# Attention with plain transpositions, shares scaled by ScalarE, and values projected by features

### What does this kernel compute?

```python
def context_attention(q, k, v, sink):
    ...
    s = jnp.einsum('bqhgd,bkhd->bhgqk', qg, k).astype(jnp.float32) * (HEAD_DIM ** -0.5)
    s = jnp.concatenate([s, sink_column(sink, s.shape)], axis=-1)
    p = jax.nn.softmax(s, axis=-1)[..., :-1].astype(v.dtype)
    return jnp.einsum('bhgqk,bkhd->bqhgd', p, v).reshape(b, lc, Q_DIM)

def windowed_attention(q, k, v, kc, vc, sink):
    ...
    s_loc = jnp.where(valid[None, :, None, None], s_loc, -jnp.inf)
    logits = jnp.concatenate([s_loc, s_ctx, sink_column(sink, s_loc.shape)], axis=-1)
    p = jax.nn.softmax(logits, axis=-1).astype(v.dtype)
    n_loc = 3 * ATT_BLOCK
    o = (jnp.einsum('bnhgqk,bnkhd->bnqhgd', p[..., :n_loc], vb)
         + jnp.einsum('bnhgqc,bchd->bnqhgd', p[..., n_loc:n_loc + lc], vc))
    return o.reshape(b, L, Q_DIM)
```

### What does the change do?

The products that turn the shares against a diagonal matrix become plain transpositions, and ScalarE multiplies the shares by the reciprocals in place ahead of them. VectorE's reciprocal moves ahead of the next maximum. The mask is added by an fp32r product (copies of the identity and the mask are made once). The values are projected like the keys, features on the partitions, copied to SBUF and turned by four transpositions in the middle of the third pair of projections. The weighted values of the latent steps alternate between the two heads (two column halves of the array); those of the context steps take both blocks of queries in one product.

```diff
@@ -187,7 +187,8 @@
         V = take(TB, P)
         SS = [take(2, T), take(2, L)]
         PTS = [take(2, T), take(2, L)]
-        DIA = take(2, 2, P)
+        MASKR, IDENTR = take_r("mask_r", LB, P), take_r("ident_r", P)
+        VT = PTS[0][:, 0, :]
         ROW = SS[0]
         ropec = take(NROPE)
         cosT, sinT = ropec[:, 0:L], ropec[:, L:2 * L]
@@ -291,6 +292,7 @@
         rot_ready, rope_done, kk_ready = sem("rot_ready"), sem("rope_done"), sem("kk_ready")
         sc_ready, sc_used, nm_ready, exp_ready, pn_ready = (sem(n) for n in
                                                             ("sc_ready", "sc_used", "nm_ready", "exp_ready", "pn_ready"))
+        rec_ready, vt_ready, v_done, mask_ready = (sem(n) for n in ("rec_ready", "vt_ready", "v_done", "mask_ready"))
         pt_ready, pt_copied, pv_ready, att_out = (sem(n) for n in ("pt_ready", "pt_copied", "pv_ready", "att_out"))
         abo_added, dn_added, so_added = sem("abo_added"), sem("dn_added"), sem("so_added")
         gate_done, ff_done = sem("gate_done"), sem("ff_done")
@@ -563,14 +565,23 @@
             last.then_inc(tile_done, 1)
             rotate(0, 6, 1, 0)
             rotate(1, 7, 2, 0)
-            for b in range(TB):
-                cols = slice(b * P, (b + 1) * P)
-                for k in range(KD):
-                    last = product(psum[:, 3, cols], HTH[:, k, cols], HTL[:, k, cols], DWH[1][:, k, P:2 * P],
-                                   DWL[1][:, k, P:2 * P], k == 0, k == KD - 1)
+            for k in range(KD):
+                last = product(psum[:, 3, :], DWH[1][:, k, P:2 * P], DWL[1][:, k, P:2 * P], HTH[:, k, :], HTL[:, k, :],
+                               k == 0, k == KD - 1)
             last.then_inc(tile_done, 1)
             rotate(-1, 6, 3, 1)
-            project(2, 0, [4, 5], T, (None, None))
+            pe.wait_ge(lo_done, 3)
+            for t in range(2):
+                for k in range(KD):
+                    last = product(psum[:, 4 + t, :], DWH[0][:, k, t * P:(t + 1) * P], DWL[0][:, k, t * P:(t + 1) * P],
+                                   HTH[:, k, :], HTL[:, k, :], k == 0, k == KD - 1)
+                last.then_inc(tile_done, 1)
+                if t == 0:
+                    pe.wait_ge(qkv_done, 4)
+                    pe.wait_ge(rope_done, 2)
+                    for b in range(TB):
+                        last = pe.transpose(psum[:, 7, b * P:(b + 1) * P], VT[:, b * P:(b + 1) * P], ident)
+                    last.then_inc(vt_ready, 1)
 
             def conv_rows(c):
 
@@ -600,7 +611,7 @@
                         pe.matmul(psum[:, 2 + h, :], Q[h * HD:h * HD + HD, 2 * g + j, i * P:(i + 1) * P],
                                   KK[h * HD:h * HD + HD, g, :], start=True, stop=False)
                     for h in range(2):
-                        last = pe.matmul(psum[:, 2 + h, (1 - i) * P:(2 - i) * P], ident, smask[:, i, :],
+                        last = pe.matmul(psum[:, 2 + h, (1 - i) * P:(2 - i) * P], IDENTR[:, :], MASKR[:, i, :],
                                          start=False, stop=True)
                 else:
                     for b in range(2):
@@ -620,7 +631,7 @@
                     for kb in range(nb):
                         dst = psum[:, 5 + h, kb * P:(kb + 1) * P] if c == 0 else \
                             psum[:, 5, (2 * h + kb) * P:(2 * h + kb + 1) * P]
-                        last = pe.matmul(dst, SS[c][:, h, kb * P:(kb + 1) * P], DIA[:, c, h, :], start=True, stop=True)
+                        last = pe.transpose(dst, SS[c][:, h, kb * P:(kb + 1) * P], ident)
                 last.then_inc(pt_ready, 1)
 
             def weighted_values(p):
@@ -629,16 +640,21 @@
                 pe.wait_ge(pt_copied, p + 1)
                 if p:
                     pe.wait_ge(att_lo, p)
-                nb = LB if c else TB
-                for h in range(2):
-                    lo, qb = (i * HD, LB + h) if c else (h * HD, i)
-                    for kb in range(nb):
-                        last = pe.matmul(psum[lo:lo + HD, 7, qb * P:(qb + 1) * P],
-                                         V[:, TB - nb + kb, g * HD:(g + 1) * HD], PTS[c][:, h, kb * P:(kb + 1) * P],
-                                         start=kb == 0, stop=kb == nb - 1)
+                if c == 0:
+                    for kb in range(TB):
+                        for h in range(2):
+                            last = pe.matmul(psum[h * HD:(h + 1) * HD, 7, i * P:(i + 1) * P], V[:, kb, g * HD:(g + 1) * HD],
+                                             PTS[0][:, h, kb * P:(kb + 1) * P], start=kb == 0, stop=kb == TB - 1)
+                else:
+                    for kb in range(LB):
+                        last = pe.matmul(psum[i * HD:(i + 1) * HD, 7, L:T].rearrange("p (b q) -> p b q", b=2),
+                                         V[:, LB + kb, g * HD:(g + 1) * HD], PTS[1][:, :, kb * P:(kb + 1) * P],
+                                         start=kb == 0, stop=kb == LB - 1)
                 last.then_inc(pv_ready, 1)
 
+            pe.wait_ge(v_done, 1)
             rotate(2, 7, 5, 2)
+            pe.wait_ge(mask_ready, 1)
             c = 0
             for p in range(18):
                 if p == 2:
@@ -1115,10 +1131,13 @@
             for tile in range(6):
                 act.wait_ge(tile_done, tile + 1)
                 if tile in (2, 3):
-                    dst = KK[:, 0, :] if tile == 2 else V.rearrange("p b d -> p (b d)")
+                    dst = KK[:, 0, :] if tile == 2 else VT
                 else:
                     dst = Q[:, tile if tile < 2 else tile - 2, :]
                 act.activation(dst, psum[:, tile, :], ACT.Copy).then_inc(qkv_done, 1)
+                if tile == 4:
+                    act.wait_ge(vt_ready, 1)
+                    act.activation(V.rearrange("p b d -> p (b d)"), psum[:, 7, :], ACT.Copy).then_inc(v_done, 1)
                 if tile % 2:
                     ahead(tile // 2)
 
@@ -1143,6 +1162,12 @@
                     else:
                         act.activation(PTS[1].rearrange("p a b -> p (a b)"), psum[:, 5, :], ACT.Copy)\
                            .then_inc(pt_copied, 1)
+                if 1 <= p < 17:
+                    c = (p - 1) % 2
+                    act.wait_ge(rec_ready, p)
+                    for h in range(2):
+                        last = act.activation(SS[c][:, h, :], SS[c][:, h, :], ACT.Copy, scale=att_s[:, c, 6, h:h + 1])
+                    last.then_inc(pn_ready, 1)
                 if p < 16:
                     act.wait_ge(nm_ready, p + 1)
                     c = p % 2
@@ -1568,11 +1593,7 @@
                 c = p % 2
                 dve.wait_ge(exp_ready, p + 1)
                 st.step(dve.tensor_tensor(att_s[:, c, 5, :], att_s[:, c, 3, :], att_s[:, c, 4, :], ALU.add))
-                st.step(dve.reciprocal(att_s[:, c, 6, :], att_s[:, c, 5, :]))
-                if p >= 2:
-                    dve.wait_ge(pt_ready, p - 1)
-                dve.tensor_tensor(DIA[:, c, :, :], ident.unsqueeze(1).broadcast_to([P, 2, P]),
-                                  att_s[:, c, 6, :].unsqueeze(2).broadcast_to([P, 2, P]), ALU.mult).then_inc(pn_ready, 1)
+                dve.reciprocal(att_s[:, c, 6, :], att_s[:, c, 5, :]).then_inc(rec_ready, 1)
 
             def values_low(p):
 
@@ -1605,6 +1626,8 @@
             dot_rows(7)
             ahead(0)
             dve.wait_ge(rope_in, 16)
+            st.inc(dve.tensor_copy(IDENTR[:, :], ident))
+            dve.tensor_copy(MASKR[:, :, :], smask).then_inc(mask_ready, 1)
             rope(0, 0, 6)
             rope(1, 1, 7)
             dot_rows(3)
@@ -1620,10 +1643,10 @@
             for p in range(20):
                 if 3 <= p < 19:
                     values_low(p - 3)
+                if 1 <= p < 17:
+                    shares(p - 1)
                 if p < 16:
                     maximum(p)
-                if 1 <= p < 17:
-                    shares(p - 1)
                 if p < 2:
                     rope(2 + p, 3 + p, 7 - p)
                 for tile in FILL_DONE[p]:
```

### What does the profiler show before the change?

The page is one execution under the profiler, slowest core; times in us unless marked ns, Lnnn a source line. Parts: engine busy times, 40 slices in busy tenths (PEclk is TensorE's granted clock), DMA queues, the critical chain, the costliest instruction groups (busy, mean ns, idle before and its releaser), DMA issues.

```text
span 2139.1 us, 26278 instructions
## 1 busy us (share of the span) xinstructions
PE 2034.1 (95%) x10068; PEld 1676.1 (78%) x10068; DVE 1504.5 (70%) x1520; ACT 1113.2 (52%) x1107; POOL 95.7 (4%) x133
## 2 busy tenths in 40 slices
PE   5999999999897999788899999999999999999997
PEld 3877778888786988667797888888888888888886
DVE  4767557643455355655548889898988989798985
ACT  3343242222123424434337777777777767777774
POOL 0000001000110000143000000000000000000000
PEclk9999989999998889999989999999999999999998
DMA  9422326532563422300057999999999999999992
GB/s 336 149 88 97 130 79 196 186 98 88 197 224 122 155 66 79 117 2 1 20 198 272 377 358 367 339 358 367 359 365 337 364 369 364 347 350 366 364 366 96
DMA packets 245246, 487.47 MB, mean 228 GB/s; under 512 B 9104, under 2 KB 86032, under 8 KB 245008
## 3 DMA queue, kind: packets, MB, share of 16 engines
q1 hardware_dynamic: 233616, 443.97, 58.4%
q0 software_dynamic: 11520, 41.95, 5.7%
HBM read 484.84 MB, written 1.05 MB: 227 GB/s over the span
## 4 chain that ended last, share of the span: by engine, by line
PE 89%; DVE 5%; ACT 4%; issue 2%; DMA 1%; SPq 0%; DVEq 0%; ACTq 0%
PE psum L476 26%; PE psum L477 25%; PE psum L478 25%; PE psum L768 1%; PE psum L955 1%; PE psum L455 1%; PE psum L623 1%; PE psum L781 1%; PE psum L636 1%; ACT psum L1245 1%; ACT dense_hi L1092 1%; PE psum L925 1%; ACT buffer L1077 1%; DMA buffer<-xT 1%; PE psum L939 1%
## 5 line engine op out<-in xcount | busy, mean ns | idle before, releaser
L1980 DVE TENSOR_TENSOR weight_lo<-buffer,weight_hi 128x2048 fp32r<-128x2048 f32 x336 | 767.9, 2290 | 116.1 <-ACT weight_hi L1322 115.0
L1322 ACT ACTIVATE weight_hi<-buffer 128x2048 fp32r<-128x2048 f32 x336 | 644.3, 1920 | 250.3 <-PE psum L478 250.3
L1454 DVE TENSOR_TENSOR dense_lo<-buffer,dense_hi 128x2048 fp32r<-128x2048 f32 x76 | 174.9, 2301 | 274.7 <-ACT dense_hi L1092 273.9
L476 PE MATMUL psum<-weight_hi,slots_hi 128*128 128x512 f32 x896 | 354.5, 396 | 1.8 <-issue 1.1
L478 PE MATMUL psum<-weight_hi,slots_lo 128*128 128x512 f32 x896 | 349.6, 390 | 0.0
L477 PE MATMUL psum<-weight_lo,slots_hi 128*128 128x512 f32 x896 | 348.8, 389 | 0.0
L476 PE MATMUL psum<-h_hi,dense_hi 128*128 128x512 f32 (+1 forms) x808 | 308.7, 382 | 20.2 <-DVE h_lo L1426 18.1
L477 PE MATMUL psum<-h_lo,dense_hi 128*128 128x512 f32 (+1 forms) x808 | 306.4, 379 | 0.0
L478 PE MATMUL psum<-h_hi,dense_lo 128*128 128x512 f32 (+1 forms) x808 | 304.7, 377 | 0.0
L1092 ACT ACTIVATE dense_hi<-buffer 128x2048 fp32r<-128x2048 f32 x76 | 145.3, 1911 | 282.5 <-PE psum L478 282.5
L476 PEld LDWEIGHTS psum<-h_hi,dense_hi 128*128 128x128 f32 x808 | 156.1, 193 | 55.0 <-issue 21.0
(11 more groups left out here) (261 smaller groups left out, 2418.0 us busy)
## 6 DMA issues: line engine op xcount, KB each, us to landing
buffer<-moe_w_gate SPq DMA_DIRECT2D x112, 1024.0 KB, 7.0
buffer<-moe_w_up SPq DMA_DIRECT2D x112, 1024.0 KB, 7.2
buffer<-moe_w_down SPq DMA_DIRECT2D x112, 1024.0 KB, 7.2
buffer<-ada_rows POOLq DMA_DIRECT2D x80, 512.0 KB, 4.7
buffer<-ssd_w_in SPq DMA_DIRECT2D x20, 1024.0 KB, 5.2
buffer<-ffn_w_gate SPq DMA_DIRECT2D x11, 1024.0 KB, 5.5
buffer<-ffn_w_up SPq DMA_DIRECT2D x11, 1024.0 KB, 5.2
buffer<-ab_w_in SPq DMA_DIRECT2D x9, 1024.0 KB, 5.3
```

The lines of the kernel that those rows point to most:

```text
L476: pe.matmul(dst, wh, xh, start=start, stop=False)
L1322: act.activation(WH[u % PAIRS][:], raw[u % RAWS], ACT.Copy).then_inc(m_hi, 1)
L1454: dve.tensor_tensor(DWL[r][:].rearrange(flat), DRAW[r], DWH[r][:].rearrange(flat).bitcast(F32), ALU.subtract).then_inc(lo_done, 1)
L1980: dve.tensor_tensor(WL[u % PAIRS][:], raw[u % RAWS], WH[u % PAIRS][:].bitcast(F32), ALU.subtract)\
```

### How fast was the old version?

| what | value |
|---|---|
| median of 3 runs | 2139.92 us (2138.03 to 2142.17) |
| profiled execution, its own time | 2140.92 us |
| its span in the trace | 2139.1 us |
| TensorE busy over the span | 2034.1 us (95%) |
| VectorE busy | 1504.5 us (70%) |
| ScalarE busy | 1113.2 us (52%) |
| granted TensorE clock, mean | 0.966 of full speed |
| attention with its projections, in the span | about 44 to 235 us |
| a ScalarE copy of 128x512, SBUF to fp32r (L1133) | 0.63 us |
| VectorE's two diagonal matrices (L1574) | 0.43 us a step |
| VectorE's weight split (L1454) | 2.29 us |

### Did it help?

The changed kernel takes 2120.33 us (median of 4 runs, 2117.68 to 2120.68), against 2140.15 us before (4 runs, 2138.03 to 2142.17). The profiled executions span 2139.1 and 2118.6 us, 20.5 us apart.

A forecast was written before the change was run, and what follows sets the result against it. TensorE's records were taken to set the pace in layer 0's attention. The steps' 17.7 us less 30% gave 12.4 us, plus 4.6 us for the values: 17 us saved, 2123 us, range 2115 to 2132.

The forecast's parts named there:

- The values: Value projections: 96 records of 128 columns become 24 of 512 plus four transpositions, saving 4.6 us.
- The turning: Turning of shares in the attention steps: fp32 products become one-record transpositions, so half goes, 10.7 us.
- The forecast's price for a transposition: Value projections: the four added transpositions were priced at 0.13 us each.
- The mask: Mask in the attention steps: two fp32 products become two single records, 8 x 0.22 = 1.8 us.
- Alternated heads: Weighted values of latent steps: two alternated column groups bring 1.51 us to about 0.85, 5.2 us in all.
- ScalarE's scaling mostly hides: Attention steps: ScalarE's two added copies a step mostly hide, as it waits for the maxima in every step.
- the case for a slower kernel: Attention steps: scaling on the chain throughout (17 us) also holds up weight splits; about 2141 to 2145 us, chance 0.03.
- 30% of the steps' gain is lost to waits for VectorE: Attention steps: with shorter TensorE steps, waits for VectorE grow, so 30% of 17.7 us is taken off.
- The sum of the steps: Attention steps: turning, mask and alternated heads, 17.7 us together, bring 12.4 us after 30% is taken off.
- Later stages shift as they are: Stages behind layer 0's attention: they should only move in time, with no gain or loss of their own.

### Why was the prediction right?

The time came out 19.8 us lower, and 17 us were forecast, inside the range. **The main cause is that TensorE, which sets the pace from the projections nearly to the end of the attention, has fewer and shorter runs of records there**: between the same marks of the two traces the projections are 4.8 us shorter and the 16 attention steps, from the first turning of shares to the first product of the output projection, 13.1 us. The forecast was 4.6 and 12.4 us. That the total came out higher still is luck in part: 2.4 us of the 20.5 between the two traces lie ahead of and behind these stretches, where nothing on TensorE changed.

- *The values: 4.6 us, since 96 records of 128 columns become 24 of 512 and four transpositions.* Found: 4.8 us between the two traces, and 4.85 us back in the projections when the values alone were projected by tokens again. In that run the whole time rose by some 8 us; 3.6 us of it come behind the first output product, in stages that the edit doesn't touch, and whether the values' form causes them or the moment at which those stages meet the clock isn't settled.
- *The turning: 10.7 us, since a transposition takes one record and an fp32 product two.* The records fell as forecast, by 10.9 us. At the end of the steps the turning is worth 7.7 us: with diagonal matrices made by VectorE again, no scaling by ScalarE and all else kept, the steps took 131.60 us instead of 123.91, as TensorE was busy 11.2 us longer but idle 3.5 us less. The forecast's price for a transposition, eight in 1.04 us in the second layer, was a little high for the four that the values need: here eight follow each other in 0.87 us. The Trainium skill, "TensorE: Matmul & The Clock Gate", part 4 on the PE-mode transpose, gives about 275 ns for a transposition of 128x128 in one kernel's context, next to a figure for bf16. The trace agrees with the duration for fp32 (273 ns in the median, 283 on average) but shows that they overlap, at 0.11 us each in a run.
- *The mask: 1.8 us.* It is 0.27 us in each of eight latent steps, 2.2 us in all instead of 0.22 and 1.8. Seven of the eight lie in the stretch of the steps, and 1.9 us came back there when the fp32 products alone were put back.
- *Alternated heads: 1.51 us to about 0.85 us in each latent step, 5.2 us.* **This term was mis-sized**: 1.05 us was reached, 3.7 us in all, and with the heads one after the other again the steps were 4.1 us longer. The forecast carried the overlap of 512-column strips on four column groups over to 128-column records on two; these overlap by 1.51/1.05 = 1.44. Which of the two, length or number of groups, makes the difference wasn't tried. The Trainium skill, "TensorEngine Tiling (Array Packing)", lists 128 rows by 64 columns as two independent tiles under "Available Configurations" and "up to 2x" under "Theoretical Speedup"; the trace agrees that the halves run together, and stays short of the limit.
- *ScalarE's scaling mostly hides.* It does: without any scaling the kernel took the same time, and the steps were 0.3 us shorter. The scaling's size, 17 us by estimate, was 17.9 us of ScalarE's time; that it would stand in the chain of every step, the case for a slower kernel, did not come about: in the changed kernel's chain it stands once, with 1.34 us. The reason given was that ScalarE waits for the maxima in every step; the busy time that was cited can't show that, but the trace of before does (14 waits, 43.2 us over the steps). That reason was not enough: **the prediction did not price VectorE's new order, on which part of the hiding rests**. With the maximum ahead of the reciprocals again, and nothing else changed, ScalarE waited 46.1 us instead of 25.5 for the reciprocals, the steps grew by 5.1 us and the ratio to the kernel before rose from 0.9903 to 0.9935. 3.1 us of the 5.1 are idle time of TensorE, the others longer records at a lower clock (0.97 instead of 0.99 over the steps). The order helps the diagonal matrices too (2.6 us, 1.1 of them idle time).
- *30% of the steps' gain is lost to waits for VectorE.* TensorE's busy time in the steps fell by 16.5 us and the steps by 13.1: 21% was lost. The wait named is there and accounts for all of it: TensorE is idle 3.4 us more, and its weighted values wait 5.6 us instead of 2.0 for the low parts that VectorE makes of the step before. The sum of the steps came close because two misses offset each other: 17.7 us of records were forecast and 16.5 found, 30% was taken off and 21% lost.
- *Later stages shift as they are.* Not quite: behind the first output product the changed kernel's trace is 1.75 us shorter, with no edit there. With the same program, that stretch took from 1898.5 to 1905.9 us in nine traces, so the 1.75 us can't be put down to the change. The granted clock differs in the same stages.

The single returns of the steps (10.3 for turning and order, 4.1 for the heads, 1.9 for the mask) add up to 16.3 us, more than the 13.1 us of all of them. Of the difference, some 2 us are busy time of TensorE, most of it in the run with the diagonal matrices, whose clock over the steps was 0.97 where the kernels before and after have 0.99. The other 1.2 us are idle time: undone one by one, the parts take back 2.2 of the 3.4 us. So none of these prices need hold in another company. The merged products of the context steps, 1.02 us before and after, were never undone alone.

### What carries over to other kernels?

Where records of one engine stand back to back in the chain, count the records that go, take their price from a run of such records rather than from one's duration, and expect that a part may be lost to waits for the other engines. Here 79% of all records saved in the attention steps arrived at their end, 69% of the turning's alone, and the mask's and the heads' in full. When work moves to an engine that waits much, look at what it waits for. Here two copies a step were nearly free on ScalarE with their producer (the reciprocals) ahead of a longer job in VectorE's order; with the longer job first the steps took 5.1 us more, against 2.6 us where there were no such copies. And an overlap of column tiles measured on long records in four groups was more than short records in two groups reached.

### What did the runs show of the hardware?

TensorE's clock in stages far behind the change differed between kernels that are the same there. The three lines are the 30 us behind the residual sums of the output projection and two stretches of 40 us at the entrance of the second layer (window, length, then PE, PEld, DVE, ACT, POOL, clock, DMA share, GB/s), first before, then the changed kernel, then the changed kernel with the values by tokens, each at the same point of its program within 1 us:

```profile
280.00:310.00 30.00, 24.71 (x110) 20.32 (x109) 17.20 (x28) 20.52 (x32) 0.00 (x0) 0.77 0.11 35
675.00:715.00 40.00, 30.79 (x192) 29.39 (x193) 18.71 (x26) 25.22 (x38) 0.00 (x0) 0.74 0.24 75
735.00:775.00 40.00, 40.00 (x206) 36.65 (x205) 17.22 (x24) 10.58 (x12) 0.00 (x0) 0.74 0.33 105
```

```profile
261.00:291.00 30.00, 24.22 (x112) 19.68 (x111) 17.37 (x28) 20.52 (x32) 0.00 (x0) 0.83 0.11 36
657.00:697.00 40.00, 31.01 (x202) 29.59 (x203) 19.88 (x25) 25.46 (x39) 0.00 (x0) 0.77 0.25 79
717.00:757.00 40.00, 40.00 (x209) 36.19 (x208) 18.19 (x25) 11.48 (x12) 0.00 (x0) 0.79 0.31 98
```

```profile
264.00:294.00 30.00, 24.75 (x109) 20.32 (x108) 17.34 (x28) 20.51 (x32) 0.00 (x0) 0.77 0.11 36
662.00:702.00 40.00, 30.85 (x189) 29.44 (x190) 18.33 (x25) 25.24 (x38) 0.00 (x0) 0.73 0.23 72
722.00:762.00 40.00, 40.00 (x208) 36.80 (x207) 17.22 (x24) 10.33 (x11) 0.00 (x0) 0.74 0.34 105
```

TensorE waits early in the first two stretches (it is busy 24 to 31 of their 30 and 40 us), and the clock is at its lower level, 1.2 of 2.4 GHz, for part of them. In the third it is at that level for part of the time although TensorE is busy throughout. In the changed kernel the clock is at the upper level for a little more of each.

The stretch behind the first output product is the same program in all nine traces. It took from 1898.5 us (heads one after the other; granted clock over the whole trace 0.968) to 1905.9 us (values by tokens; 0.963), with 1904.05 and 1902.30 us before and after (0.966 both). How much of this spread the clock makes isn't shown. But several microseconds of a trace can come or go without any edit in the stage, so parts of a few microseconds are better read between marks of the trace than from the whole time.
